# Gathering a half of the heads into every other partition, and loading layer 1's query weights ahead

### Which function is being tuned?

```python
def peer_ffn(h, wq, keys, u, v):              # h: tokens x 1024
    q = (x @ wq).reshape(ntok, 8 heads, 2, 128)
    scores = jnp.einsum('nhpd,hpkd->nhpk', q, keys)          # 128 keys per half
    sub_val, sub_idx = lax.top_k(scores, 16)
    cand = (sub_val[:, :, 0, :, None] + sub_val[:, :, 1, None, :]).reshape(ntok, 8, 256)
    top_val, top_pos = lax.top_k(cand, 16)
    e1 = jnp.take_along_axis(sub_idx[:, :, 0], top_pos // 16, axis=-1)
    e2 = jnp.take_along_axis(sub_idx[:, :, 1], top_pos % 16, axis=-1)
    expert = e1 * 128 + e2                                   # one of 16384
    g = jax.nn.softmax(top_val, axis=-1)
    act = gelu(jnp.einsum('nd,nhkd->nhk', x, u[expert]))
    return jnp.einsum('nhk,nhkd->nd', g * act, v[expert])
...
# each of 2 layers:
x = layer_norm(2 ** 0.5 * x + g1 * mix, ln1)
h = layer_norm(x) * (1.0 + sc2) + sh2
ffn = peer_ffn(h, peer_wq, peer_keys, peer_u, peer_v)
x = layer_norm(2 ** 0.5 * x + g2 * ffn, ln2)
```

### What was edited?

The two parts of four heads are put on even and odd partitions instead of lower and upper ones: the slots of a part, the partitions that its gathers write, and with them the tiles that hold its turned numbers. The whole table of numbers and gates is turned once more behind both parts. In `normalise` of layer 1 the sync engine issues the first four query weights, the keys and the iota; their tiles and semaphores now live around both functions. h is turned back into rows behind the last query in `own_experts` rather than at the end of `normalise`, and VectorE subtracts its low half behind both picks.

```diff
                     ffn = eb("ffn", [P, D_MODEL])
-                    with nc.sbuf_tensor("h3T", [P, KC, P], F32) as h3T:
-                        normalise(nc, rows, h3T, modT, 16, PS, ident, 1, hrow=hrow)
-                        own_experts(nc, D, layer, h3T, hrow, picks, ffn[:], row_loaded[BUFS_DENSE:], PS, ident)
+                    with ExitStack() as part:
+                        h3T = tile(nc, part, "h3T", [P, KC, P])
+                        wt, keys, iota = tile(nc, part, "wqt", [P, QUERY_BUFS, KC, P]), tile(nc, part, "keys", [P, 16, P]), tile(nc, part, "iota", [P, P])
+                        ahead = [(wt[:, b], D["wq"][layer, b], query_loaded[b]) for b in range(QUERY_BUFS)]
+                        ahead[1:1] = [(keys[:], D["keys"][layer], keys_loaded), (iota[:], D["c_iota"], keys_loaded)]
+                        normalise(nc, rows, h3T, modT, 16, PS, ident, 1, ahead=ahead)
+                        own_experts(nc, D, layer, h3T, hrow, picks, ffn[:], row_loaded[BUFS_DENSE:], PS, ident, wt, keys, iota, query_loaded, keys_loaded)
                     finish(nc, D, layer, ffn, rows, gcol, PS, ident, 1)
...
-def normalise(nc, x, hT, modT, first, PS, ident, nt, hi=None, lo=None, hrow=None, store=None, weights=None):
+def normalise(nc, x, hT, modT, first, PS, ident, nt, hi=None, lo=None, hrow=None, store=None, weights=None, ahead=()):
...
                         sp.dma_start(first_weights(weights[0], i)[0].rearrange("p (k n) -> p k n", k=KC), weights[1][i]).then_inc(S(f"w{i}_loaded"), 16)
+                for to, source, loaded in ahead:
+                    sp.dma_start(to, source).then_inc(loaded, 16)
                 if store is not None:
...
-def own_experts(nc, D, layer, hT, hrow, picks, out, row_loaded, PS, ident):
-
-    BUFS, WB, PARTS, HEADS_IN = len(row_loaded), 4, 2, 4
+def own_experts(nc, D, layer, hT, hrow, picks, out, row_loaded, PS, ident, wt, keys, iota, query_loaded, keys_loaded):
+
+    BUFS, WB, PARTS, HEADS_IN = len(row_loaded), QUERY_BUFS, 2, 4
     GROUPS = 2 * HEADS_IN
     HP = P // PARTS
-    with Phase(nc, PICK_SEMS + "k_loaded w0_loaded w1_loaded w2_loaded w3_loaded acc_ready q_dve q_act s_ready s_dve s_act kept index_ready rest_ready zeroed h_hi h_lo one_ready told dots "
+    with Phase(nc, PICK_SEMS + "acc_ready back_turned row_kept q_dve q_act s_ready s_dve s_act kept index_ready rest_ready zeroed h_hi h_lo one_ready told dots "
                    "gelu_ready weight_ready added") as ph:
...
         K = pick_tiles(ph, HEADS_IN)
-        iota, scores, keys = ph.sb("iota", [P, P]), ph.sb("scores", [P, PARTS, GROUPS, P]), ph.sb("keys", [P, 16, P])
-        wt, qT = ph.sb("wqt", [P, WB, KC, P]), ph.sb("pqT", [P, 2, P])
+        scores, qT = ph.sb("scores", [P, PARTS, GROUPS, P]), ph.sb("pqT", [P, 2, P])
         number, index, gate = ph.sb("x_number", [P, P]), ph.sb("x_index", [P, P], U32), ph.sb("x_gate", [P, P])
-        raised, upper = ph.sb("x_raised", [HP, P]), ph.sb("x_upper", [HP, P], U32)
+        half_number, half_index = ph.sb("x_half_number", [HP, P]), ph.sb("x_half_index", [HP, PARTS, P], U32)
         ring = ph.sb("x_ring", [P, BUFS, 2 * D_MODEL])
...
         def slot_of(part):
-            return picks[:, :, part * HP:(part + 1) * HP]
+            return picks[:, :, part::PARTS]
...
             def _(sp):
-                for g in range(16):
-                    if g >= WB:
-                        sp.wait_ge(S("acc_ready"), g - WB + 1)
-                    sp.dma_start(wt[:, g % WB], D["wq"][layer, g]).then_inc(S(f"w{g % WB}_loaded"), 16)
-                    if g == 0:
-                        sp.dma_start(keys[:], D["keys"][layer]).then_inc(S("k_loaded"), 16)
-                        sp.dma_start(iota[:], D["c_iota"]).then_inc(S("k_loaded"), 16)
+                for g in range(WB, 16):
+                    sp.wait_ge(S("acc_ready"), g - WB + 1)
+                    sp.dma_start(wt[:, g % WB], D["wq"][layer, g]).then_inc(query_loaded[g % WB], 16)
...
                 for part in range(PARTS):
-                    q = slice(part * HP, (part + 1) * HP)
                     seconds(part)
-                    pool.wait_ge(S("kept"), 3 * part + 1)
-                    if part:
-                        pool.tensor_copy(upper[:], raised[:]).then_inc(S("index_ready"), 1)
-                        pool.wait_ge(S("index_ready"), part + 1)
-                    else:
-                        pool.tensor_copy(index[q], number[q]).then_inc(S("index_ready"), 1)
-                        pool.wait_ge(S("index_ready"), 1)
+                    pool.wait_ge(S("kept"), part + 1)
+                    pool.tensor_copy(half_index[:, part, :], half_number[:]).then_inc(S("index_ready"), 1)
+                    pool.wait_ge(S("index_ready"), part + 1)
                     for n in range(BUFS):
-                        where = (upper if part else index)[0:HP, n:n + 1]
-                        pool.indirect_dma_start(ring[q, n, :], None, D["puv"], bass.IndirectOffsetOnAxis(where, 0)).then_inc(row_loaded[n], 16)
+                        where = bass.IndirectOffsetOnAxis(half_index[:, part, n:n + 1], 0)
+                        pool.indirect_dma_start(ring[part::PARTS, n, :], None, D["puv"], where).then_inc(row_loaded[n], 16)
                 pool.wait_ge(S("rest_ready"), 1)
...
                 def queries_of(g):
-                    pe.wait_ge(S(f"w{g % WB}_loaded"), 16 * (g // WB + 1))
+                    pe.wait_ge(query_loaded[g % WB], 16 * (g // WB + 1))
                     if g >= 2:
...
                     pe.wait_ge(S("seconds_ready"), part + 1)
-                    rows = (part + 1) * HP
+                    pe.transpose(PS[0:HP, 6 + part, 0:P], picks[:, 1, part::PARTS], ident[:]).then_inc(S("turned"), 1)
+
+                def turn_whole():
                     for i in range(2):
-                        mm = pe.transpose(PS[0:rows, 6 + part, i * P:(i + 1) * P], picks[:, 1 + i, 0:rows], ident[:])
-                    if part:
-                        mm = pe.transpose(PS[0:HP, 6 + part, 2 * P:3 * P], picks[:, 1, HP:P], ident[:])
+                        mm = pe.transpose(PS[:, 6, (1 + i) * P:(2 + i) * P], picks[:, 1 + i, :], ident[:])
                     mm.then_inc(S("turned"), 1)
...
                 queries_of(0)
-                pe.wait_ge(S("k_loaded"), 32)
+                pe.wait_ge(keys_loaded, 32)
                 for g in range(1, 16):
...
                 scores_of(15)
+                wait_kept(pe, "q", 15)
+                for k in range(KC):
+                    mm = pe.transpose(PS[:, k // 4, (k % 4) * P:(k % 4 + 1) * P], hT[:, k, :], ident[:])
+                mm.then_inc(S("back_turned"), 1)
                 wait_kept(pe, "s", 15)
...
                     turn(part)
+                turn_whole()
                 pe.wait_ge(S("one_ready"), 1)
...
                 keep_scores(GROUPS - 1)
-                dve.wait_ge(S("h_hi"), 1)
-                dve.tensor_tensor(lo[:], hrow[:], hi[:].bitcast(F32), ALU.subtract).then_inc(S("h_lo"), 1)
                 dve.wait_ge(S("s_dve"), GROUPS)
-                dve.wait_ge(S("k_loaded"), 32)
+                dve.wait_ge(keys_loaded, 32)
                 best, pick = vector_picks(dve, S, K, scores, None, slot_of, iota, PS, HEADS_IN, True)
...
                 pick(1)
-                dve.wait_ge(S("kept"), 5)
-                dve.tensor_copy(index[HP:P], number[HP:P]).then_inc(S("rest_ready"), 1)
+                dve.wait_ge(S("h_hi"), 1)
+                dve.tensor_tensor(lo[:], hrow[:], hi[:].bitcast(F32), ALU.subtract).then_inc(S("h_lo"), 1)
+                dve.wait_ge(S("kept"), PARTS + 1)
+                dve.tensor_copy(index[:], number[:]).then_inc(S("rest_ready"), 1)
                 for n in range(OWN):
...
                 def keep_turned(part):
-                    q = slice(part * HP, (part + 1) * HP)
                     act.wait_ge(S("turned"), part + 1)
                     if part:
-                        act.activation(raised[:], PS[0:HP, 6 + part, 2 * P:3 * P], ACT.Copy).then_inc(S("kept"), 1)
-                    act.activation(number[q], PS[q, 6 + part, 0:P], ACT.Copy).then_inc(S("kept"), 1)
-                    act.activation(gate[q], PS[q, 6 + part, P:2 * P], ACT.Copy).then_inc(S("kept"), 1)
-
-                act.activation(hi[:], hrow[:], ACT.Copy).then_inc(S("h_hi"), 1)
+                        act.wait_ge(S("index_ready"), part)
+                    act.activation(half_number[:], PS[0:HP, 6 + part, 0:P], ACT.Copy).then_inc(S("kept"), 1)
+
+                def keep_whole():
+                    act.wait_ge(S("turned"), PARTS + 1)
+                    act.activation(number[:], PS[:, 6, P:2 * P], ACT.Copy).then_inc(S("kept"), 1)
+                    act.activation(gate[:], PS[:, 6, 2 * P:3 * P], ACT.Copy).then_inc(S("kept"), 1)
+
...
                 keep_scores(15)
+                act.wait_ge(S("back_turned"), 1)
```

(9 more changed lines are left out.)

### What does the profiler show before the change?

How to read it: one execution, slowest core, us unless ns; L and a number is a source line. 1 busy time by engine, 2 the same in 40 slices (tenths; PEclk the granted TensorE clock), 3 DMA queues, 4 the chain that set the end, 5 groups by cost and what they waited for, 6 DMA issues and landing times. The chain is left out here.

```text
span 3202.8 us, 55959 instructions; the slowest of 8 cores (3168.3 to 3202.8 us)
## 1 busy us (share of the span) xinstructions
PE 2780.3 (87%) x22566; PEld 2361.9 (74%) x22566; DVE 1927.2 (60%) x3936; ACT 1044.3 (33%) x1913; POOL 1039.1 (32%) x803
## 2 busy tenths in 40 slices
PE   5997999776899795999999999995997997755997
PEld 3896888763898785888888988893786887542443
DVE  3643555567298894777777777776642555454333
ACT  2333444221343352333333333332333542111111
POOL 1341100123666782333333322325341101015321
PEclk8998999778899897999999999996988998777999
DMA  6631000120454358999999999974740001139997
GB/s 198 242 106 29 3 3 3 57 70 13 147 155 145 128 237 265 297 302 286 306 310 306 304 308 308 309 253 163 260 133 28 3 3 57 70 120 231 338 336 268
DMA packets 178935, 568.30 MB, mean 177 GB/s; under 512 B 16630, under 2 KB 88438, under 8 KB 154360
## 3 DMA queue, kind: packets, MB, share of 16 engines
q1 hardware_dynamic: 128344, 336.12, 32.6%
q0 software_dynamic: 49760, 226.52, 21.0%
q10 hardware_dynamic: 576, 2.10, 0.2%
HBM read 527.94 MB, written 36.73 MB: 176 GB/s over the span
## 5 line engine op out<-in xcount | busy, mean ns | idle before, releaser
L2710 PE MATMUL PS<-hh,uh 128*128 128x384 f32 x768 | 260.1, 339 | 9.0 <-DVE ul L2795 8.9
L2864 POOL DMA_INDIRECT x_ring<-pu,x_index x128 | 164.6, 1286 | 317.6 <-DVE x_dot L2891 298.7
L2721 PE MATMUL PS<-vh,wh 128*128 128x512 f32 x768 | 239.7, 393 | 30.4 <-DVE wl L2822 30.4
L2710 PE MATMUL PS<-hh,ul 128*128 128x384 f32 x768 | 259.6, 338 | 0.0
L2710 PE MATMUL PS<-hl,uh 128*128 128x384 f32 x768 | 259.3, 338 | 0.0
L2802 DVE TENSOR_TENSOR vl<-v,vh 128x1024 fp32r<-128x1024 f32 x128 | 156.8, 1225 | 157.5 <-ACT vh L2747 157.5
L2864 POOL DMA_INDIRECT x_ring<-pv,x_index x128 | 141.4, 1105 | 322.8 <-DVE ffn L2897 271.2
L2721 PE MATMUL PS<-vl,wh 128*128 128x512 f32 x768 | 238.8, 392 | 0.0
L2721 PE MATMUL PS<-vh,wl 128*128 128x512 f32 x768 | 238.6, 392 | 0.0
L2349 DVE CUSTOM_DVE_ANT_0 x_ring<-x_ring,PS 128x1024 f32<-128x1024 f32 x88 | 107.5, 1221 | 165.6 <-DMA x_ring<-puv,x_index 121.0
L601 POOL TENSOR_TENSOR w_lo<-w_raw,w_hi 128x1024 fp32r<-128x1024 f32 (+2 forms) x44 | 132.1, 3002 | 217.1 <-ACT w_hi L672 217.1
(11 more groups left out here) (531 smaller groups left out, 7182.9 us busy)
## 6 DMA issues: line engine op xcount, KB each, us to landing
v<-pv SPq DMA_DIRECT2D x32, 2048.0 KB, 14.8
u<-ut SPq DMA_DIRECT2D x96, 512.0 KB, 13.0
wts<-v SPq DMA_DIRECT2D x12, 2048.0 KB, 7.4
g<-wts SPq DMA_DIRECT2D x32, 768.0 KB, 25.5
rows<-w_mod SPq DMA_DIRECT2D x22, 1024.0 KB, 7.4
w_raw<-w_ch SPq DMA_DIRECT2D x36, 512.0 KB, 5.2
wm<-w_mod SPq DMA_DIRECT2D x18, 1024.0 KB, 8.4
s_raw<-wq SPq DMA_DIRECT2D x32, 512.0 KB, 3.5
```

The costliest lines, as they stand in the source:

```text
L2710: mm = pe.matmul(PS[:, 6 + h % 2, 0:TD], wt[:, h % 2, k, :], x[:, k, 0:TD], start=(n == 0), stop=(n == 3 * KC - 1))
L2721: mm = pe.matmul(PS[:, 2 * o + c, :], wt[:, t % 2, toks], x[:, t % 2, c * 512:(c + 1) * 512], start=(t == 0 and n == 0), stop=(t == P - 1 ...
L2864: pool.indirect_dma_start(W["ring"][:, b, :], None, D["pu" if n < P else "pv"], where).then_inc(W["row_loaded"][b], 16)
```

### How fast was the old version?

| | |
|---|---|
| time, median of 3 runs | 3382.53 us (3214.92 to 3412.9) |
| the profiled execution's own time | 3204.95 us |
| its span, slowest core (all cores) | 3202.8 us (3168.3 to 3202.8) |
| busy, share of the span | PE 87%, DVE 60%, ACT 33%, POOL 32% |
| HBM | 176 GB/s over the span |
| layer 1's second normalisation starts | 2816.0 us into the span |
| first gather issued | 2880.6 us |

### What did the forecast say?

The prediction took the gathered stream's bytes over DMA rate as the bound. 26 + 11 - 3 = 34 us off 3205 us gave 3171 us; it forecast 3176 us, range 3155 to 3375 us.

### What happened to the run time?

Faster: a run takes 0.75% less time than it did.

| | kernel before | changed kernel |
|---|---|---|
| time, median of 8 runs | 3219.94 us | 3187.18 us |
| ratio, 95% interval | | 0.9925 (0.9896 to 0.9954) |
| profiled execution, slowest core | 3204.95 us | 3214.99 us |
| statistics to first gather, mean of 8 cores | 62.8 us | 54.5 us |
| first gather to the last token's dot product | 298.4 us | 287.6 us |

0.75% of 3220 us is 24 us. Two of the three times known at first (3412.9 and 3382.53 us) came from disturbed runs, which the ratio leaves out. The profiled execution doesn't show the gain in its span, since cores 0, 1 and 3 came to the normalisation late (at 2831.2, 2839.4 and 2820.8 us; before, the eight came between 2783.0 and 2817.3). So I measure the stage from the normalisation's statistics on.

What follows compares the result with a forecast made beforehand.

Steps and rivals of the forecast that it cites:

- half-gathers ran at half rate because of their partitions: First half's 28 half-gathers: 64 neighbouring partitions get half of the ways into SBUF, so 210 GB/s, half of 425.
- 26 us come back: Half-gathers on every other partition run at 337 GB/s, so their 14.7 MB take 44 us instead of 70.
- 3 us of idle DMA engines: Between the halves' gathers: 7.3 MB take 22 us at 337 GB/s, so the DMA engines idle some 3 us.
- the second half's gathers start 24.5 us behind the first half's: Gather starts at 2880.6 and 2905.1 us, set 24.5 us apart by VectorE's picking.
- the front brings 11 us: Before the first gather: earlier query weights and keys, h's turn-back and VectorE's subtraction moved away, 11 us in all.
- the second query's matmuls 10 us earlier: Front: queries start near 2824 us and the second near 2826 instead of 2835.9, 10 us.
- 1 us from the subtraction: Front: VectorE's subtraction of 1.2 us leaves the path of the first half.
- TensorE isn't the limit: Token stream: TensorE, full, does 4 rows in 10 us, 2.5 us each, against 3.1 us each in the middle.

Runs made afterwards that it cites:

- the second trace: The changed kernel run once more, unedited, on one chip with the kernel before: ratio 0.9908 (0.9873 to 0.9944), 283.3 us from first gather to last dot product.

### Why was the prediction right in direction and too large?

The change has two parts. The interleaving puts the two halves of the heads, each gathered for the first 14 tokens by gathers of 64 rows, on every other partition instead of on 64 neighbouring ones. The front loads query weights and keys ahead, and moves the turning back of h and a subtraction out of the way of the first gather. The stage behind the first gather, named below, ends at the last token's dot product; its times are means of eight cores where nothing else is said.

The main cause of the gain is where a gather of 64 rows writes. Into 64 neighbouring partitions it ran at about 210 GB/s in every trace, whatever the neighbour core did; into every other partition at about 300 GB/s while the neighbour core half-gathered too, and at 410 while the neighbour loaded nothing. With the interleaving alone the kernel was 0.54% faster (0.17 to 0.90%), about 17 us of 3220, and its stage behind the first gather took 282.3 us instead of 298.4. With the front alone it was 0.12% faster, within the noise. Both together gave 0.75% in one set of runs and 0.92% in another (24 and 30 us); the prediction said 34 us. Its sum gives 3171 us, and the forecast of 3176 us has 5 us more for which no term stands; the median of the changed kernel was 3187 us.

- **That half-gathers ran at half rate because of their partitions: right.** With the halves put back on neighbouring partitions, and as many rows per gather, the rate fell back to 208 GB/s and the stage to 300.4 us.
- **That 26 us come back, less 3 us of idle DMA engines, 23 in all: too large.** The stage behind the first gather became 10.8 us shorter in one pair of traces and 16.9 us in the other. The mis-sized term is the rate: I gave each core 337 GB/s in the half-gathers and took all other loads as unchanged. First, two half-gathering neighbours got 293 and 297 GB/s. On core 5 the DMA engines had brought 14.0 MB after 50 us, against the 14.7 MB in 47 us of the forecast and 10.1 MB in 50 us before. At 295 instead of 337 GB/s 14.7 MB take 50 us instead of 44, an estimate of 6 us. Second, a slow core had been a gift to its neighbour. Before, from 2920 to 2930 us, core 0 loaded whole rows at 426 GB/s while core 1 was at 207 with its half-gathers:

```profile
2920.00:2930.00 10.00, 10.00 (x32) 5.32 (x31) 4.58 (x7) 1.79 (x7) 3.75 (x4) 1.00 1.01 426
```
```profile
2920.00:2930.00 10.00, 10.00 (x31) 5.03 (x31) 4.92 (x8) 1.84 (x8) 3.54 (x4) 1.00 1.02 207
```

  Two neighbours that both load whole rows get 330 to 340 each. That agrees with the Trainium skill, "HBM Reference", under "Specifications (TRN2)": a pair of cores shares its HBM, and one alone measures about 425 GB/s. What the interleaving gives a core it partly takes from its neighbour; how much of the missing time that is wasn't measured by itself. The trace read for the forecast was that of the core that ended last, which loaded at 401 and 425 GB/s from 3150 to 3170 us, its neighbour being done. In the changed kernel that core and its neighbour ran in step (statistics 0.7 us apart) and it ended at 327. At 425 instead of 330 GB/s, 20 us are some 6 us of loads.

  So it counts how far apart two neighbours start. The stage behind the first gather by that distance, in us, on cores whose VectorE wasn't held up (see below) for the kernels with the interleaving:

| first gathers of two neighbours apart | halves on neighbouring partitions (kernel before, two traces) | interleaved (changed kernel, two traces) | interleaving alone |
|---|---|---|---|
| under 1 | | 286.4 | |
| 7 to 10 | 300.7 to 301.9 | | |
| 15 to 19 | 298.5 to 298.9 | 277.9 to 283.3 | |
| 20 to 25 | 296.4 to 297.7 | | 277.5 to 279.7 |

  At like distances the gain is some 18 us rather than 23.
- **That the second half's gathers start 24.5 us behind the first half's, by VectorE's picking: right on four cores only.** I had read one core. On the four cores of one die (0 to 3 in one pair of traces, 4 to 7 in the other) it took 32 to 35 us. The kernel before didn't feel it, as 7.3 MB at 210 GB/s take 35 us. In the changed kernel the first half lands in 18 to 25 us and the DMA engines then stand idle for some 10 us. The four held-up cores took 290.6 us against 284.5, and in the second trace 287.5 against 279.1; before, 300.0 against 296.9, and 299.2 against 301.1. On the four cores that weren't held up in that second pair the gain was 22 us. That it is so near the forecast's 23 is in part luck: their first gathers stood 8 to 9 us apart before and 17 to 19 after. With all gathers put behind both picks no core was held up (first gather at 79 to 81 us on all eight).
- **That the front brings 11 us: 8.3 and 9.6 us.** The prediction had the second query's matmuls 10 us earlier, and 1 us from the subtraction. On core 5 the second query ended 8 us earlier, and the subtraction's 1.1 us came on top. The missing 2 us are the price of the first query: the prediction gave it 2 us, from 2824 to 2826. It runs at a granted clock of 0.50 (the lower level, 1.2 GHz), after 2.9 us in which TensorE stood idle, and in the kernel before, also at 0.50 and after 6.5 us idle, it had taken 3.78 us:

```profile
2831.09 3.78 PE L2270 MATMUL PS<-h3T,wqt 128*128 128x128 f32 x16 [6.49 <-DMA wqt<-wq]
```

  In the changed kernel the first two queries follow each other at once and take 6.1 us together, with the clock rising on the way. Windows of core 5 in the changed kernel:

```profile
2797.00:2800.00 3.00, 3.00 (x15) 3.00 (x16) 0.00 (x0) 0.07 (x1) 1.02 (x2) 0.50 0.98 308
2800.00:2803.00 3.00, 2.92 (x22) 2.65 (x22) 0.38 (x2) 0.00 (x0) 0.00 (x0) 0.82 0.93 335
```

- **That TensorE isn't the limit, at 2.5 us a token against 3.1 us of loads: right.** With all rows gathered whole and behind both picks, TensorE had the same tokens to work through and the stage took 273.5 us, which is 92.3 MB at 337 GB/s. (The stream is 88 tokens of 128 rows of 8 KB, 1.05 MB a token; the prediction's "88 rows of 8 KB per token" says this wrongly, but its sums use the right bytes.)

### What carries over to other kernels?

When a gather or a load fills only part of the partitions, spread it over all of them with a stride: here that was worth about 17 us, while the same half-gathers into 64 neighbouring partitions were no better than waiting 25 us and gathering whole. Before adding up a gain in DMA rate, look at every core's rate beside its neighbour's: what limits two cores together can't be won twice. And when loads get faster, look for the step that they used to hide, on all cores and not only on the one of the page.

### What did the runs show of the hardware that I had not expected?

- VectorE was held up for 7 to 10 us in short searching instructions while gathers ran, on the four cores of one die at a time, before and after the change, and on none when no gather was issued before both picks were done. The labels of the waits name a load that isn't part of this stage; what VectorE waited for stays open, and so does why one die alone. Core 2 of the changed kernel:

```profile
2862.78 0.15 DVE L2114 COPY k_mark<-iota 128x1 f32<-128x1 f32 x1 [1.73 <-DMA g<-wts]
2862.85 0.59 DVE L2129 MAX8 k_tv<-k_cand 128x8 f32<-128x64 f32 x4
2866.28 0.15 DVE L2114 COPY k_mark<-iota 128x1 f32<-128x1 f32 x1 [2.83 <-DMA g<-wts]
```

- GpSimd's addition of 0.40 us took 1.40 beside VectorE's subtraction of two tiles in SBUF, and the second half's gathers came 1 us later in every kernel with the new front (29.8 to 29.9 us against 28.5 to 28.9), which fits the addition's 1.0 us more. The Trainium skill, "SBUF — State Buffer", under "Who interferes with whom", says that a VectorE instruction with two SBUF inputs contends with a GpSimd instruction that reads SBUF; the trace agrees.
- Two neighbours that half-gather into interleaved partitions got 293 and 297 GB/s, less than the 330 to 340 of whole rows, with the DMA engines as busy. Why wasn't tried.
